# Output products that take whichever block's unit is ready, and latent attention begun with block 0

**Profile.** The page is one execution under the profiler, slowest core; times in us unless marked ns, Lnnn a source line. Parts: engine busy times, 40 slices in busy tenths (PEclk is TensorE's granted clock), DMA queues, the critical chain, the costliest instruction groups (busy, mean ns, idle before and its releaser), DMA issues.

```text
span 1604.1 us, 19785 instructions
## 1 busy us (share of the span) xinstructions
PE 1580.2 (99%) x7742; PEld 1305.2 (81%) x7742; DVE 962.3 (60%) x1258; ACT 810.0 (50%) x1075; POOL 61.7 (4%) x87
## 2 busy tenths in 40 slices
PE   7999999999999999999899999999999999999998
PEld 5888888888888888888788888888888777888887
DVE  6665568566553766447666553755558877666542
ACT  5544455456543655437545543644447654455431
POOL 2000011000000100001000000000002100000000
PEclk9999999999999999999999999999999999999999
DMA  8764566466564565545256564655566333565551
GB/s 259 241 195 162 191 225 210 148 194 220 169 202 144 182 231 182 186 157 184 67 183 214 171 198 152 190 190 185 169 181 187 113 124 122 181 210 178 177 169 68
DMA packets 129997, 285.17 MB, mean 178 GB/s; under 512 B 15522, under 2 KB 30112, under 8 KB 129904
## 3 DMA queue, kind: packets, MB, share of 16 engines
q1 hardware_dynamic: 126784, 275.37, 53.1%
q0 software_dynamic: 2640, 7.59, 1.7%
q10 hardware_dynamic: 480, 0.93, 0.2%
HBM read 282.78 MB, written 1.06 MB: 177 GB/s over the span
## 4 chain that ended last, share of the span: by engine, by line
PE 97%; DVE 2%; ACT 1%; DMA 0%; issue 0%; POOL 0%; SPq 0%; DVEq 0%; ACTq 0%
PE ps L963 30%; PE ps L965 30%; PE ps L964 30%; PE ps L953 4%; PE ps L1182 1%; PE ps L1035 0%; PE ps L1152 0%; DMA w_raw<-in_ffn_w_up 0%; PE ps L1148 0%; PE ps L1135 0%; DVE w_lo L1494 0%; PE ps L1145 0%; PE ps L1140 0%; PE ps L1137 0%; DVE stat L1740 0%
## 5 line engine op out<-in xcount | busy, mean ns | idle before, releaser
L1494 DVE SCALAR_TENSOR_TENSOR w_lo<-w_raw,gcol,w_hi 128x1024 fp32r<-128x1024 f32 (+4 forms) x412 | 448.9, 1120 | 234.0 <-ACT w_hi L1258 232.8
L963 PE MATMUL ps<-w_hi,nT_hi 128*128 128x512 f32 (+2 forms) x1504 | 577.3, 384 | 3.4 <-DVE w_lo L1494 1.8
L965 PE MATMUL ps<-w_hi,nT_lo 128*128 128x512 f32 (+2 forms) x1504 | 565.2, 376 | 0.0
L964 PE MATMUL ps<-w_lo,nT_hi 128*128 128x512 f32 (+2 forms) x1504 | 564.6, 375 | 0.0
L1258 ACT ACTIVATE w_hi<-w_raw,gcol 128x1024 fp32r<-128x1024 f32 (+4 forms) x412 | 406.8, 1018 | 238.1 <-PE ps L965 229.5
L963 PEld LDWEIGHTS ps<-w_hi,nT_hi 128*128 128x128 f32 x1504 | 284.7, 189 | 53.2 <-issue 3.2
L965 PEld LDWEIGHTS ps<-w_hi,nT_lo 128*128 128x128 f32 x1504 | 284.5, 189 | 52.1
L1489 DVE TENSOR_TENSOR w_lo<-w_raw,w_hi 128x1024 fp32r<-128x1024 f32 x172 | 208.7, 1223 | 194.2 <-ACT w_hi L1250 192.9
L964 PEld LDWEIGHTS ps<-w_lo,nT_hi 128*128 128x128 f32 x1504 | 285.0, 190 | 47.1
L1250 ACT ACTIVATE w_hi<-w_raw 128x1024 fp32r<-128x1024 f32 x172 | 180.7, 1058 | 198.5 <-PE ps L965 197.6
L963 PE MATMUL ps<-w_hi,f_hT_hi 128*128 128x512 f32 x528 | 209.0, 396 | 0.0
(11 more groups left out here) (285 smaller groups left out, 1040.0 us busy)
## 6 DMA issues: line engine op xcount, KB each, us to landing
w_raw<-in_ffn_w_gate SPq DMA_DIRECT2D x264, 256.0 KB, 3.2
w_raw<-in_ffn_w_up SPq DMA_DIRECT2D x264, 256.0 KB, 4.0
w_raw<-in_ffn_w_down SPq DMA_DIRECT2D x132, 512.0 KB, 4.3
w_raw<-in_w_in SPq DMA_DIRECT2D x36, 512.0 KB, 4.3
w_raw<-in_gmlp_w_in SPq DMA_DIRECT2D x32, 512.0 KB, 4.9
w_raw<-in_gmlp_w_out SPq DMA_DIRECT2D x16, 512.0 KB, 4.4
w_raw<-in_mla_w_o SPq DMA_DIRECT2D x8, 512.0 KB, 3.8
w_raw<-in_w_out SPq DMA_DIRECT2D x8, 512.0 KB, 4.6
```

The costliest lines, as they stand in the source:

```text
L963: e.matmul(dst, x[0], w[0], start=start, stop=False, skip_group_check=True)
L964: e.matmul(dst, x[0], w[1], start=False, stop=False, skip_group_check=True)
L965: return e.matmul(dst, x[1], w[0], start=False, stop=stop, skip_group_check=True)
L1494: ins = e.scalar_tensor_tensor(out=w_lo[:, j % SPLIT, at], in0=w_raw[:, j % RAW, at], scalar=gcol[:, row:row + 1], in1=hi[:, at].bitcast(F ...
```

**Timings so far.**

- time, median of 3 runs: 1604.34 us (1603.93 to 1605.71)
- the profiled execution: 1605.94 us, span 1604.1 us
- TensorE (PE) matmuls busy: 1580.2 us, 99% of the span
- VectorE (DVE) busy: 962.3 us, 60%
- ScalarE (ACT) busy: 810.0 us, 50%
- GpSimd (POOL) busy: 61.7 us, 4%
- DMA: 285.17 MB, mean 178 GB/s
- chain that ended last: PE 97%, DVE 2%, ACT 1%

**Reference program.**

```python
# gMLP: u, sv are 256 x 2048
return (u * sv.reshape(b, s, GMLP_HALF)) @ w_out                       # "gmlp_out"

# latent attention: queries in two blocks of 128, block 0 sees keys 0..127, block 1 keys 0..255
for blk in range(s // Q_BLOCK):
    q0, q1 = blk * Q_BLOCK, (blk + 1) * Q_BLOCK
    sc = (jnp.einsum('bqhd,bkhd->bhqk', q_nope[:, q0:q1], k_nope[:, :q1])
          + jnp.einsum('bqhr,bkr->bhqk', q_rope[:, q0:q1], k_rope[:, :q1]))
    ...
    p = jax.nn.softmax(sc, axis=-1).astype(v.dtype)
    outs.append(jnp.einsum('bhqk,bkhd->bqhd', p, v[:, :q1]))
o = jnp.concatenate(outs, axis=1).reshape(b, s, N_HEADS * V_DIM)
return o @ w_o                                                         # "mla_out"

# second block: o_a, o_b are 256 x 512
merged = jax.nn.sigmoid(ga) * (o_a @ w_branch_a) + jax.nn.sigmoid(gb) * (o_b @ w_branch_b)   # "branch"
x = x + merged @ w_out                                                 # "x_out"
```

**Change tried.** The four kinds of output products (`gmlp_out`, `mla_out`, `branch`, `x_out`) no longer follow a fixed order of units: `as_ready` takes, at each step of the planned clock, the unit whose input is done first by the plan, block 0's at a tie, with block 0 at most 8 units ahead and block 1 never ahead of block 0. Where no unit is ready, time passes and the chains go on. The body of `run` becomes `take`. The chains of latent attention are begun for block 0 and then block 1, instead of block 1 and then block 0.

```diff
+            self.take(g, b, i)
+
+    def as_ready(self, g, lead=8):
+
+        n, at = len(g.units), [0, 0]
+
+        def ready(b):
+            return max(self.done.get(arrival(b, kt)[0], 1e8) for kt, _, _, _, _, _, arrival in g.pieces[at[b]])
+
+        while at[1] < n:
+            now, ways = self.clock["PE"], []
+            if at[0] < n and at[0] - at[1] < lead:
+                ways.append((max(ready(0), now), 0))
+            if at[1] < at[0]:
+                ways.append((max(ready(1), now), 1))
+            when, b = min(ways)
+            if when > now:
+                self.pass_time()
                 self.pump()
+                continue
+            self.take(g, b, at[b])
+            at[b] += 1
...
-def in_halves(n):
-
-    return [(b, i) for i0 in (0, n // 2) for b in range(NB) for i in range(i0, i0 + n // 2)]
...
-        g = Group(("gmlp_out",), yT, out_of(tbank, "yT"), add_chain("gmlp_out", True, "f1"), 8, in_halves(16))
+        g = Group(("gmlp_out",), yT, out_of(tbank, "yT"), add_chain("gmlp_out", True, "f1"))
         groups["gmlp_out",] = g.add(w_gmlp_out, [(0, BANK, "D0"), (BANK, BANK, "D1")])
-        plan.group(g)
+        plan.as_ready(g)
...
-            for b in (1, 0):
+            for b in range(NB):
                 first = [plan.seen(*c, half_, k) for c in (("kT",), ("qn",)) for k in range(2)] + [plan.seen("qr_turn", half_, b)]
                 plan.chain(2, *first, *att_items("mla", b, half_, 2 * half_ + b))
...
-        g = Group(("mla_out",), nT, o_arrival, add_chain("mla_out", True, "f3"), 4, in_halves(8))
+        g = Group(("mla_out",), nT, o_arrival, add_chain("mla_out", True, "f3"))
         groups["mla_out",] = g.add(w_o, [(0, BANK, "D0"), (BANK, BANK, "D1")])
-        plan.group(g)
+        plan.as_ready(g)
...
-            plan.group(g)
-        g = Group(("x_out",), mT, out_of(tbank, "mT"), add_chain("x_out", False, "f5"), 7)
+            plan.as_ready(g)
+        g = Group(("x_out",), mT, out_of(tbank, "mT"), add_chain("x_out", False, "f5"))
         groups["x_out",] = g.add(w_out, [(0, BANK, "D0"), (BANK, BANK, "D1")])
-        plan.group(g)
+        plan.as_ready(g)
```

More of the change, by code:

```diff
@@ L419, in run @@
         for g, b, i in order:
[L420 to L436, removed]
-                self.pump()
-            self.turn()
+            self.take(g, b, i)
[12 more added lines that the diff above has]
+                self.pass_time()
+                self.pump()
+                continue
+            self.take(g, b, at[b])
+            at[b] += 1
@@ new lines, in take @@
+    def take(self, g, b, i):
+        n = len(g.units)
+        if g.units[i] == min(g.last_unit(p[4]) for p in g.pieces[-1] + g.pieces[0]):
+            self.finish(b)
+        if i == 0:
+            while not self.pair_free():
+                self.pass_time()
+            self.take_pair((*g.name, b), g.emptied_by(b))
+        self.wait_for(*{arrival(b, kt)[0] for kt, _, _, _, _, _, arrival in g.pieces[i]})
+        self.step((g, b, i))
+        self.need(g.units[i])
+        us = sum(matmuls(width, 3) for _, _, _, width, _, _, _ in g.pieces[i])
+        self.clock["PE"] = max(self.clock["PE"], self.split_done[g.units[i]]) + us
+        if b == 1:
+            self.used([(g.units[i], None)])
+        if i == n - 1:
+            self.chain(b, *g.chain(b))
+        if self.split_ahead() < 3:
@@ L439, in run @@
             self.pump()
-def in_halves(n):
-    return [(b, i) for i0 in (0, n // 2) for b in range(NB) for i in range(i0, i0 + n // 2)]
+        self.turn()
+        self.pump()
 def t5_buckets(rel, n_buckets=32, max_distance=128):
```

**Forecast.** TensorE was taken to bound the kernel nearly everywhere; 2.8 + 0.6 + 0.8 us of idle time and half a microsecond of clock, about 4.7 us, gave 1599.6 us, range 1596.2 to 1603.6.

**Outcome.** The kernel now needs 0.54% less time.

The changed kernel takes 1596.32 us (median of 4 runs, 1595.29 to 1597.75) against 1604.61 us before (4 runs, 1603.93 to 1605.71). The ratio is 0.9946 with a 95% interval of 0.9934 to 0.9959: 8.3 us, or half a per cent, less. The profiled execution after took 1595.55 us, with a span of 1593.7 us.

A forecast was written before the change was run, and what follows sets the result against it.

The forecast's parts named there:

- The order in which the attention of the blocks is begun: Latent attention: with block 0 begun first, its normalization should come ahead of block 1's maximum, returning most of 3.6 us.
- the price of the clock: Clock of 0.95 from 800 to 832 us, costing up to about 1.6 us; half a microsecond expected back.
- only latent attention has something to win: Latent attention and its output product have idle time; gMLP and merged output products run nearly gapless, can only keep or lose.
- the 3.6 us stall: TensorE's longest gap in latent attention, waiting for normalization of block 0's second half; 2.8 us expected back.
- two short waits of TensorE for VectorE's attention steps: Latent attention: about half of two short waits for m_p, one of 0.9 us, expected back; 0.6 us counted.
- the wait at the entry to the next feed-forward stage: The 1.5 us wait for nT_lo shrinks if block 0's sum ends earlier; 0.8 us counted.
- the idle time together: TensorE's idle time around latent attention: expected gains of 2.8 + 0.6 + 0.8 us.
- all that could be won was 8.8 us: From 770 to 832 us: idle time of 5.68 + 1.53 us and 1.6 us of clock as upper limit.
- late weight splits and block 1's late last step: Next stage's splits start late, block 1's last attention step lies unhidden: some 4 us more, 1608 us; slower, chance 0.06.

**Why the prediction was right in direction and too small.**

The main cause: in the kernel before, the plan gave the latent attention's output product one of the three pairs of PSUM banks before its input was there. The attention steps queued for the other two pairs, block 0's first half was split for the output units only at 798.90 us, and TensorE stood still for 3.6 us, up to 799.0 us. With that pair taken after the wait for the input, and nothing else changed in the source, the kernel took 1597.84 us against 1604.81 us, a ratio of 0.9955 (0.9940 to 0.9970), of the 0.9946 (0.9934 to 0.9959) of the whole change. `as_ready` does this by the way, because it only starts a unit whose input is done.

The order in which the attention of the blocks is begun, which the prediction had in mind, is a second way out of the same stall: with block 0 begun first, and the output product still in its fixed order with the pair taken early, the kernel took 1599.65 us, a ratio of 0.9966 (0.9954 to 0.9978). Either alone gives most of the gain, and these two intervals overlap.

The gain was forecast at 4.7 us, and 8.3 were measured. The step of the prediction that failed is the price of the clock. Half a microsecond was counted for it, as a part of what a clock of 0.95 costs over 32 us. In the traces it was one drop, with the clock at 0.50 (the lower of its two levels) between 802 and 804 us, behind TensorE's 3.6 us of standing still, and it is there with its whole 1.7 us or not at all: with the gap filled by matmuls whose sums nobody reads, the clock from 800 to 804 us was 1.00 instead of 0.58. The clock in the rest of the kernel was put at nothing without a reason. There the profiled execution before had two more drops of 1.7 us, in the second block's attention, that the one after did not have. Clock measured 5.1 us between the two profiled executions and, as an estimate from the medians, 8.3 - 5.3 (idle time of the profiled executions) = 3.0 us.

Point by point:

- That only latent attention has something to win, and that the gMLP, branch and merged products stay as they were: right as far as TensorE's order and waits go. With the new rule on those products alone the ratio was 1.0001 (0.9992 to 1.0010). Branch and merged units even keep their old order; only 14 of the gMLP product's 32 units moved. The row that was read for the gMLP product, 330 to 375 us, holds only its end, but the whole of it (301.3 to 348.5 us) has no gap either.
- That the 3.6 us stall comes back for the most part, 2.8 us: right, and more, all of it went. The reason given was half wrong. VectorE was to normalize block 0 ahead of block 1's maximum; it does not (796.43 against 792.08 us). TensorE was to fill the time with block 0's output units; it does (from 795.50 us). Nor was block 0's earlier start needed: with block 1 begun first and `as_ready` kept, the kernel took 1597.70 us.
- That about half of two short waits of TensorE for VectorE's attention steps, 0.79 and 0.89 us, goes: the sum has 0.6 us for it, where half is 0.8; one wait of 0.56 us was left, so 1.1 went.
- That the wait at the entry to the next feed-forward stage shrinks because block 0's sum ends earlier, worth 0.8 us: it went from 1.5 us to nothing, and with the old order of units put back (block 0 first, pair late) it returned, at 1597.91 us. But a new wait of 1.49 us ahead of the first output unit took its place, so the net was nothing.
- That the idle time together came near its forecast, 4.2 us against 5.3, is therefore in part luck: one term of it came to nothing, and the others to more than was counted.
- That all that could be won was 8.8 us, the idle time and the missing clock from 770 to 832 us: 5.2 us of that idle time and 1.7 of that clock were won there. The total comes near 8.8 only with the clock drops elsewhere.
- That late weight splits and block 1's late last step could bring as much stall as before, 1608 us: no sign of it. TensorE's waits for `w_lo` were 1.8 us before and 1.7 after, and from 800 to 832 us it was busy 32.00 of 32.00 us.

About 1.3 us of the 3.0 stay without a shown cause. Going by the profiled executions they lie in the drops of the second block's attention, where the order of TensorE's work was not changed. The kernel before had two of those drops in its profiled execution, the kernel with the new rule on the other products alone, which has the stall too, had one, and the six other kernels had none, though single runs of these read mean clocks of 0.997 to 0.999 too. The mean clocks fit: at most 0.998 in 30 of 30 runs of the kernel before (the profiled executions with three and with two drops read 0.996 and 0.998), 1.000 in 6 of 11 runs of the one with the filled gap. Why a drop at 800 us should bring another at 1275 us, no run here shows.

The Trainium skill, "TensorE: Matmul & The Clock Gate", section "Part 1: The HAM clock gate", says that the clock has two states, half and full rate, and that idleness lets it fall; the trace agrees around 800 us, with 0.50 in the two microseconds behind the gap and 1.00 where the gap is filled, while the two later drops came with TensorE busy. The Trainium skill, "Trainium Kernel Development and Optimization", section "Best Practices", says that consistent gaps can mean that on-chip memory, PSUM among it, ran out; here the gap came once, behind one reserved pair, and freeing it took 7.21 us of idle time to 2.64.

**What to carry to other kernels.**

Take a scarce buffer when the work that fills it can start, not when it is first thought of: a pair of banks that waits empty is missing from every chain before it. When a change alters both an order and the moment at which a resource is claimed, test each by itself; here the order got the credit in the forecast, while the later claim alone gave a ratio of 0.9955 and the order alone 0.9966, of 0.9946 for both. Count a mean clock under 1 behind a gap as a drop with a price of its own, to be added to the gap, look in narrow stretches for where it reads 0.5, and look through the whole span for others.

**What the runs showed of the hardware.**

Each of the three drops of the clock in the trace of the kernel before cost the same 1.7 us (4.00 x 0.42, 5.00 x 0.34 and 10.00 x 0.17 us). Only the first followed a standstill of TensorE (3.6 us); the other two came in the second block's attention with TensorE shown busy throughout (5.00 of 5.00 and 10.00 of 10.00 us). Both of these began right behind score matmuls that use only 64 and 8 of TensorE's 128 rows, four groups in a row from 1271.14 us and again from 1295.66 us. The first two groups of the earlier four:

```profile
1271.14 0.70 PE L1137 MATMUL ps<-x_fkT,x_fqT 64*128 64x256 f32 x4
1271.77 1.12 PE L1148 MATMUL ps<-x_ncumT,cst 8*128 8x256 f32 x4
```

These matmuls alone do not decide it: in the kernel with the filled gap the same ones began at 1271.19 us, and the clock behind them was 1.00. The drops came and went: a kernel with the same order of work there had neither of the two, another had one, and the mean clock over the span went from 0.995 to 0.998 in 30 runs of the kernel before.
